# A two-layer decoder step on eight cores: when norms are flushed, how the even mixer's work is ordered, and which loads come first

**Trace summary.** One profiled execution on the slowest core, in us unless ns is written; L12 is line 12 of the kernel. 1 busy time (PEld: TensorE's weight loads), 2 busy tenths in 40 slices (PEclk: granted clock), 3 DMA queues, 4 the chain that ended last, 5 costly groups with the idle time before them and its releaser, 6 DMA issues.

```text
span 2793.5 us, 34703 instructions; the slowest of 8 cores (2779.5 to 2793.5 us)
## 1 busy us (share of the span) xinstructions
PE 2647.1 (95%) x14264; PEld 1283.3 (46%) x14264; DVE 1138.9 (41%) x1986; ACT 726.6 (26%) x1279; POOL 297.4 (11%) x409
## 2 busy tenths in 40 slices
PE   5899999988699999999789999999999999999987
PEld 1454444435344444444344444444444444444433
DVE  2322232676662422326432323237666224232554
ACT  2211101434641111115431010123224211101354
POOL 0200000002600000001320000000000000000033
PEclk8999999999899999999899999999999999999988
DMA  8132221053323221221032122211321422222112
GB/s 169 38 54 35 38 36 27 17 103 60 79 47 53 38 35 31 41 47 25 1 57 35 31 42 38 34 23 23 58 35 23 70 38 36 36 38 34 23 38 98
DMA packets 61903, 124.93 MB, mean 45 GB/s; under 512 B 8624, under 2 KB 29104, under 8 KB 61744
## 3 DMA queue, kind: packets, MB, share of 16 engines
q0 software_dynamic: 34992, 92.36, 20.5%
q1 hardware_dynamic: 26752, 30.36, 3.6%
HBM read 200.90 MB, written 15.08 MB: 77 GB/s over the span
## 4 chain that ended last, share of the span: by engine, by line
PE 88%; DVE 5%; ACT 2%; DMA 2%; POOL 2%; issue 1%; SPq 0%; POOLq 0%; DVEq 0%; ACTq 0%
PE ps L495 88%; DVE h L474 2%; POOL x L467 1%; ACT scr L458 1%; DMA x<-xT 1%; DVE scr L467 1%; DVE scr L474 1%; ACT L458 1%; DMA o_dw_p<-scr 1%; DMA ring<-wts 0%; DVE x L474 0%; DVE x L467 0%; SPq L515 0%; ACT hid L458 0%; DVE us L474 0%
## 5 line engine op out<-in xcount | busy, mean ns | idle before, releaser
L495 PE MATMUL ps<-h,ring 128*128 128x512 bf16 (+1 forms) x9120 | 1727.9, 351 | 26.1 <-DVE h L474 15.4
L495 PEld LDWEIGHTS ps<-h,ring 128*128 128x128 bf16 x9120 | 826.1, 99 | 911.0 <-issue 56.9
L458 ACT ACTIVATE scr<-ps 128x512 f32<-128x512 f32 (+1 forms) x673 | 355.2, 533 | 1554.3 <-PE ps L495 1510.0
L495 PE MATMUL ps<-hid,ring 128*128 128x512 bf16 (+1 forms) x3840 | 719.0, 349 | 23.6 <-DVE x L467 22.9
L467 DVE TENSOR_TENSOR hid<-ps,scr 128x512 bf16<-128x512 f32 (+1 forms) x440 | 269.0, 611 | 1013.7 <-PE ps L495 1007.5
L495 PEld LDWEIGHTS ps<-hid,ring 128*128 128x128 bf16 x3840 | 346.7, 98 | 394.0 <-DVE x L467 24.3
L474 DVE SCALAR_TENSOR_TENSOR x<-ps,x 128x512 f32<-128x512 f32 (+1 forms) x480 | 282.3, 607 | 260.1 <-PE ps L495 259.7
L515 POOL DMA_DIRECT2D ring<-wts x237 | 125.8, 536 | 2298.1 <-PE ps L495 2239.4
L474 DVE SCALAR_TENSOR_TENSOR h<-x,par,nrs 128x512 bf16<-128x512 f32 (+1 forms) x320 | 209.1, 696 | 109.8 <-ACT nrs L458 109.6
L458 ACT ACTIVATE h<-x 128x512 bf16<-128x512 f32 (+1 forms) x248 | 136.4, 567 | 202.2 <-DVE x L474 127.7
L467 POOL TENSOR_TENSOR x<-x,scr 128x512 f32<-128x512 f32 (+1 forms) x88 | 105.2, 1209 | 150.1 <-DVE scr L474 149.2
(11 more groups left out here) (70 smaller groups left out, 591.4 us busy)
## 6 DMA issues: line engine op xcount, KB each, us to landing
ring<-wts POOLq DMA_DIRECT2D x96, 512.0 KB, 6.2
ring<-wts POOLq DMA_DIRECT2D x68, 256.0 KB, 5.0
ring<-wts POOLq DMA_DIRECT2D x64, 224.0 KB, 4.4
x<-xT SPq DMA_DIRECT2D x32, 256.0 KB, 7.0
yT<-x SPq DMA_DIRECT2D x32, 256.0 KB, 2.2
ring<-wts POOLq DMA_DIRECT2D x8, 768.0 KB, 8.4
u_pm<-us SPq DMA_DIRECT2D x4, 544.0 KB, 4.2
uc<-u_pm SPq DMA_DIRECT2D x4, 544.0 KB, 4.2
```

Source lines behind the costliest of these rows:

```text
L458: S.op("act", lambda e: e.activation(out=out, in_=in_, func=func, **kw), reads=rd, writes=[out])
L495: ins = e.matmul(ps_ap, l, r, start=st, stop=sp)
```

**Timings so far.**

| | us |
|---|---|
| three runs | 2909.96, 2787.91, 2789.01 |
| median | 2789.01 |
| the profiled execution | 2795.07 |
| its span, slowest core (core 7) | 2793.5 |
| spans of the eight cores | 2779.5 to 2793.5 |
| TensorE busy | 2647.1 (95%) |
| VectorE busy | 1138.9 (41%) |
| ScalarE busy | 726.6 (26%) |
| GpSimd busy | 297.4 (11%) |

**Computes.**

```python
for i in range(2):                                  # D_MODEL 1024, D_FF 2816
    x = x + 0.5 * swiglu(rmsnorm(x, norm_ffn[i, 0]), w_gate_up[i, 0], w_down[i, 0])
    h = rmsnorm(x, norm_mix[i])
    if i == 0:                                      # even mixer
        xa, va, ga = split(h @ w_in_even)           # 512 + 512 + 512 columns
        pooled = trailing_mean(xa, windows=(2, 4, 8, 16)) - xa   # 4 groups of 128
        pa = group_linear(pooled, pool_proj) * pool_scale
        u = va * sigmoid(ga)
        yb = silu(layernorm(causal_depthwise_conv(u, width=31) + dw_bias))
        x = x + concat(pa, yb) @ w_out_even
    else:                                           # odd mixer
        gb, gc, xv = split(h @ w_in_odd)
        x = x + (gb * causal_depthwise_conv(gc * xv, width=3)) @ w_out_odd
    x = x + 0.5 * swiglu(rmsnorm(x, norm_ffn[i, 1]), w_gate_up[i, 1], w_down[i, 1])
    gate = sigmoid(rmsnorm(x, norm_ple[i]) @ w_ple_gate[i])      # embedding stage ("ple")
    x = x + gate * rmsnorm(p[i] @ w_ple_proj[i], norm_ple_proj[i])
y = rmsnorm(x, norm_final)
```

**Modification.**

`ensure(b)` now flushes only norms that were recorded in an earlier stage (a stage counter stands in the tag), so a norm that an embedding block records for the next stage stays in the list while the next block is computed; there it is recorded after the next block's fourth item with a delay of 4.0 us of matmul time (1.0 for the last two), and squares are issued three items late in place of one. In the even mixer each item computes gated and pooled projections of one block, with weight tiles joined. The 30-column state output is gathered in a tile of its own and stored once, in place of four stores out of scratch tiles. GpSimd subtracts the mean from its two quarters before it adds the eight held products, which are now those of block 3. At the start, all weight tiles wait for the fifth piece of block 0 of x, and then only on each other; block 1 of x waits for the second weight tile. The two masks come in a DRAM input of their own and no longer in the parameters. The first norm's sums are one matmul group for each channel group. The stage counter goes up at the head of each stage's function, not shown below.

```diff
-EVEN_ORDER = [("vg", 0), ("xa", 3), ("vg", 1), ("xa", 2), ("vg", 2), ("xa", 1), ("vg", 3), ("xa", 0)]
+EVEN_ORDER = [(0, 3), (1, 2), (2, 1), (3, 0)]
...
-            for i, (kind, j) in enumerate(EVEN_ORDER):
-                tiles.append(((kind, j), 2048 if kind == "vg" else 1024))
-                if i == 1:
+            for j, c in EVEN_ORDER:
+                tiles.append((("vgxa", j), 3072))
+                if j == 0:
...
+    O_DP = alloc("o_dp", [128, 4, 30], F32)
...
+    stage = [0]
+
     def ensure(b):
-        while any(st[0] <= b for st in pend):
+        while any(st[0] <= (stage[0] - 1, b) for st in pend):
...
-    def push_norm(b, gname, SQ, delay=2.0):
+    def push_norm(b, gname, SQ, delay=2.0, split=False, own=False):
...
-            mm_group(pb[:, 0:n], [(ONES[:, :], SQ[:, c, c0:c0 + n]) for c in range(8)])
+            (mm_split if split else mm_group)(pb[:, 0:n], [(ONES[:, :], SQ[:, c, c0:c0 + n]) for c in range(8)])
...
+        tag = (stage[0] - own, b)
+        pend.append([tag, pet[0] + delay, stats])
...
-            pend.append([b, 0.0, mk(c)])
+            pend.append([tag, 0.0, mk(c)])
...
+    W.gate = (x0_tk[4],)
     W.fill(1)
-    W.gate = (x0_tk,)
-    W.fill(2)
-    x1_tk = load_x(1, gate=(W.tk[("gu", 0, 0, 1)],), sems="x1")
-    W.gate = (x1_tk,)
+    W.gate = ()
     W.fill()
-    W.gate = ()
+    load_x(1, gate=(W.tk[("gu", 0, 0, 1)],), sems="x1")
...
-    push_norm(0, "norm_ffn00", H, delay=0.0)
+    push_norm(0, "norm_ffn00", H, delay=0.0, split=True)
...
-                        push_norm(b_, next_first, H, delay=0.0)
+                        push_norm(b_, next_first, H, delay=0.0, own=True)
...
-                ud = scratch()
-                dve_stt(ud[:, 0:30], th[:, n - 30:n], 1.0, vh[:, n - 30:n], ALU.add, ALU.mult)
-                dma("sp", d_o_dp[:, j, :], ud[:, 0:30], f"odp{j}")
+                dve_stt(O_DP[:, j, :], th[:, n - 30:n], 1.0, vh[:, n - 30:n], ALU.add, ALU.mult)
...
-            mm_group(pb[:, 0:n], [(wt[:, k, :], H[:, k, c0:c0 + n]) for k in range(8)])
+            mm_group(pb[:, 0:n], [(wt[:, k, 256:384], H[:, k, c0:c0 + n]) for k in range(8)])
...
-            kind, j = EVEN_ORDER[t]
-            S.label = "even_" + kind
-            if kind == "vg":
-                vg_item(j, b)
-            else:
-                pool_item(j, b)
-            tick(3)
+            j, c = EVEN_ORDER[t]
+            S.label = "even_vg"
+            vg_item(j, b)
+            tick(2)
             pp_run()
-            if oi >= 10 and built[0] < CWN:
+            S.label = "even_xa"
+            pool_item(c, b)
+            tick(2)
+            pp_run()
+            if oi >= 6 and built[0] < CWN:
                 build_cw("dve")
             if last[t] == oi:
-                W.done((kind, j))
-                if kind == "vg":
-                    tk = dma("sp", d_u[j * 128:(j + 1) * 128, :, :], US[j][:, :, :], f"us{j}")
-                    g0 = 8 * j
-                    dve_memset(UC[:, g0:g0 + 8, 0:4], 0.0)
-                    dma("sp", UC[:, g0:g0 + 8, 4:4 + ROWC], ucv[:, g0:g0 + 8, :], f"uc{j}", extra=(tk,))
+                W.done(("vgxa", j))
+                tk = dma("sp", d_u[j * 128:(j + 1) * 128, :, :], US[j][:, :, :], f"us{j}")
+                g0 = 8 * j
+                dve_memset(UC[:, g0:g0 + 8, 0:4], 0.0)
+                dma("sp", UC[:, g0:g0 + 8, 4:4 + ROWC], ucv[:, g0:g0 + 8, :], f"uc{j}", extra=(tk,))
+        dma("sp", d_o_dp[:, :, :], O_DP[:, :, :], "odp")
...
-        def out_item(mo, b, ks, via_act=False):
+        def out_item(mo, b, ks, hold=None):
             c0, n_ = BLOCKS[b]
             pb = bank()
             mm_group(pb[:, 0:n_], [(W.get(("oute", k))[:, mo * 128:(mo + 1) * 128], HID[:, k, c0:c0 + n_])
                                    for k in ks])
             xs = X[:, mo, c0:c0 + n_]
-            if via_act:
+            if hold is not None:
                 t = scratch()
                 act(t[:, 0:n_], pb[:, 0:n_], AF.Copy)
-                tt("pool", xs, xs, t[:, 0:n_], ALU.add)
+                hold.append((xs, t[:, 0:n_]))
             else:
                 dve_tt(xs, pb[:, 0:n_], xs, ALU.add)
 
-        pre = [(mo, b) for b in range(NB - 1) for mo in range(8)]
+        held = []
+
+        def drop(k):
+            for _ in range(k):
+                xs, t = held.pop(0)
+                tt("pool", xs, xs, t, ALU.add)
+
         ln_sub(1, "pool")
+        ln_sub(3, "pool")
         ln_sub(0, "dve")
-        NVA = 8
-        for i, (mo, b) in enumerate(pre):
-            if i == NVA:
-                ln_mul(0)
-                ln_mul(1)
-                ln_sub(3, "pool")
-                ln_sub(2, "dve")
-                ln_mul(2)
-                ln_mul(3)
-                to_time(0, "pool")
-                to_time(1, "pool")
-            out_item(mo, b, range(4), via_act=i < NVA)
+        for mo in range(8):
+            out_item(mo, NB - 2, range(4), hold=held)
+        ln_mul(0)
+        ln_mul(1)
+        ln_sub(2, "dve")
+        ln_mul(2)
+        ln_mul(3)
+        drop(4)
+        to_time(0, "pool")
+        to_time(1, "pool")
+        drop(4)
+        for b in range(NB - 2):
+            for mo in range(8):
+                out_item(mo, b, range(4))
         to_time(2, "act")
...
-                sqq.append(mo)
-                if len(sqq) > 1:
-                    square(HID, sqq.pop(0), b)
+                sqq.append((mo, b))
+                if len(sqq) > 3:
+                    square(HID, *sqq.pop(0))
                 if b == NB - 1:
                     W.done(("pleg", l, mo))
+                if b and mo == 3:
+                    push_norm(b - 1, next_g, HID, delay=4.0 if b < NB - 1 else 1.0)
                 tick()
-            while sqq:
-                square(HID, sqq.pop(0), b)
-            push_norm(b, next_g, HID, delay=8.0)
+            if b == NB - 1:
+                while sqq:
+                    square(HID, *sqq.pop(0))
+        push_norm(NB - 1, next_g, HID, delay=1.0)
```

More of the change, by code:

```diff
@@ L53 @@
 _padd("ln_bias", CG)
-_padd("cmask", 128)
-_padd("qmask", 128)
 NPAR = _pc
-EVEN_ORDER = [("vg", 0), ("xa", 3), ("vg", 1), ("xa", 2), ("vg", 2), ("xa", 1), ("vg", 3), ("xa", 0)]
+EVEN_ORDER = [(0, 3), (1, 2), (2, 1), (3, 0)]
 def weight_tile_list():
@@ L111, in pack_weights @@
             t = np.stack([w[m * 128:(m + 1) * 128, mo * 128:(mo + 1) * 128] for m in HPARTS[pi]], axis=1)
-        elif kind == "vg":
+        elif kind == "vgxa":
             j = key[1]
+            c = 3 - j
             w = inp["w_in_even"][0]
             t = np.concatenate([_kc(w[:, 512 + j * 128:512 + (j + 1) * 128]),
[L116 to L119, removed]
+                                _kc(w[:, 1024 + j * 128:1024 + (j + 1) * 128]),
+                                _kc(w[:, c * 128:(c + 1) * 128])], axis=2)
         elif kind == "pp":
@@ L171, in pack_params @@
     p[:, PCOL["sc_w"]:PCOL["sc_w"] + 24] = sc.T.reshape(8, 128, 3).transpose(1, 0, 2).reshape(128, 24)
-    i = np.arange(128)
-    p[:, PCOL["cmask"]:PCOL["cmask"] + 128] = (i[:, None] // 8 == i[None, :] // 8)
-    p[:, PCOL["qmask"]:PCOL["qmask"] + 128] = (i[:, None] % 8 == i[None, :] % 8)
     return p
@@ L349, in build_program @@
     d_cvw = nc.dram_tensor("convw", [128, CG, 40], F32, kind="ExternalInput").ap()
+    d_msk = nc.dram_tensor("masksin", [128, 256], F32, kind="ExternalInput").ap()
     d_gpr = nc.dram_tensor("gpprow", [128, 2, D], F32, kind="ExternalInput").ap()
@@ L405, in build_program @@
     ONES = alloc("ones", [128, 128], BF16)
-    CMASK = alloc("cmaskb", [128, 128], BF16)
-    QMASK = alloc("qmaskb", [128, 128], BF16)
+    MASKS = alloc("masks", [128, 256], BF16)
+    CMASK, QMASK = MASKS[:, 0:128], MASKS[:, 128:256]
     WPG = alloc("wpg", [128, 2, 256], BF16)
@@ L610, in stats @@
             box.append(rs)
-        pend.append([b, pet[0] + delay, stats])
+        tag = (stage[0] - own, b)
+        pend.append([tag, pet[0] + delay, stats])
         def mk(c):
@@ L637, in load_x @@
             return dma_group("sp", pairs, f"xsem{b}", extra=gate)
-        for c, (o_, i_) in enumerate(pairs):
-            tk = dma("sp", o_, i_, f"{sems}_{c}", extra=gate)
-        return tk
+        return [dma("sp", o_, i_, f"{sems}_{c}", extra=gate) for c, (o_, i_) in enumerate(pairs)]
     dma("sp", PAR[:, :], d_par[:, :], "psem")
@@ L673, in build_program @@
             tt("pool", H[:, c, c0:c0 + n], X[:, c, c0:c0 + n], X[:, c, c0:c0 + n], ALU.mult)
-    dve_copy(CMASK[:, :], pcol("cmask", 0, 128))
-    dve_copy(QMASK[:, :], pcol("qmask", 0, 128))
     def late_loads():
@@ L681, in late_loads @@
         dma("pool", CVW[:, :, :], d_cvw[:, :, :], "cvsem")
+        dma("pool", MASKS[:, :], d_msk[:, :], "msksem")
         dma("sp", d_o_ps[:, :, 0:7 * NS], d_stp[:, :, 8 * NS:15 * NS], "osem_a")
@@ L720, in ffn @@
     def ffn(l, f, next_g, first=False):
+        stage[0] += 1
         for pi, part in enumerate(HPARTS):
@@ L803, in build_cw @@
```

(14 more changed lines are left out.)

**Estimate beforehand.** TensorE was taken to set the end, so only its waits, and the clock that falls with them, could be won back. The terms 48 + 11 + 11 + 5 = 75 us took 2789 to 2714 us, range 2690 to 2745.

**Effect.** The edit saved 1.8% of the run time.

The changed kernel took 2738.98 us in the median, against 2789.24 us before: a ratio of 0.982, with a 95% interval of 0.9801 to 0.9839. It is 50.3 us faster, where 75 were forecast, and lies within the forecast range. The most likely case of the forecast, faster by over 2% (0.72), did not come: the ratio lies within 2%, which had 0.25.

What follows compares the result with a forecast made beforehand.

Steps and rivals of the forecast that it cites:

- the embedding stage: Embedding stages of both layers: TensorE no longer waits for squares when a norm is flushed at the next block's start; 48 us.
- The prediction's way to the other side: Embedding stages: a norm's logarithm holds ScalarE, tanh come late, the 39.6 us return as bank waits; 2780 us, no separate chance.
- The even output: Even output: GpSimd's second subtraction starts ahead of its eight additions, shortening TensorE's wait for VectorE's additions; 11 us.
- The even projections: Even projections: pairing pooling with gated matmuls evens VectorE's load, the small store frees a scratch tile; 11 us of pooled-tile waits.
- The first loads: Kernel start: 5 of the 6.8 us wait for weights won, as block 1 of x now shares the transfers.

**Why the prediction was right in its direction and short in two terms.**

**The main cause of the gain is the embedding stage, as forecast.** The prediction counted 48 us there; the two stages fell by 27.4 and 24.0 us, 51.4 together. With the embedding stage and the norm tags alone, put into the kernel before, it took 2735.8 us, a ratio of 0.9817 against 0.982 for the whole change. TensorE's waits for squares went from 39.6 us in nine waits to one of 4.4. TensorE's idle time in the two stages fell by 34.6 us; the other 16.8 are busy time (185.7 to 168.8 us), which goes with the granted clock: 0.89 in layer 0's stage before and 0.98 now. Sizing the term by the time per matmul of the next stage (0.185 us) took in both.

**Its reason was only half of the mechanism.** The prediction gave the flush at the head of the next block as what stalls. Without the flush, and nothing else changed, the kernel took 2763.2 us, against 2787 us of the kernel before beside it: 24 of the 51 us that the new flush rule and the reworked embedding stage gave together. (The sums are queued after four items of the next block, not after three as the prediction read the code.) The wait then came back in another form: 29.2 us in 27 short waits for banks, because ScalarE stood before each square for GpSimd's addition, and the next tanh behind it. With squares three items late in addition the kernel took 2732 to 2734 us, the whole gain; recording the norm after the next block's fourth item was not needed. The prediction's way to the other side had named this form (waits for banks because tanh comes late) but with another culprit, the logarithm of the norm. The late squares without the new flush rule were not tried.

**The even output was right.** 11 us were counted for GpSimd's subtraction ahead of its additions; the stage fell by 8.9 us and the long wait from 20.2 to 11.7. What remains is VectorE's six large operations, 21.0 us with two waits of 1.2 us for GpSimd among them, as the sum had assumed. The subtractions that now run beside them took 2.7 us each, where the last four had taken 1.3. No run tried this part alone.

**The even projections gained what was counted, in part by luck, and the stage behind them gave it back.** 11 us were counted as waits for pooled tiles, and the projections fell by 11.9. But on core 3 those waits fell only from 14.9 to 11.7 us and all of TensorE's idle time there from 17.0 to 11.7; the other 6.6 us are busy time (102.96 to 96.37 us), at a granted clock of 0.97 where it was 0.91, which the sum had not counted there. The pairing of items and the gathered small store were not tried apart. Behind them the convolution grew by 10.3 us. The step that failed is the sum's silence on what VectorE does at the seam. In the new order the last store of the gated input is followed at once by a clearing of 0.09 us in the memory it reads, VectorE waited 8.13 us there, and TensorE 7.6 for a square behind it. With the clearing and its load moved behind twelve convolution groups, the stage took 30.2 us again and the kernel 2725.1 us. Why the store took 8.5 us to land there and 3.7 before was not tried. In both kernels two small stores are issued just ahead of it, but in the changed one two weight tiles are issued in the 1.4 us before it, where before it was one in 1.9 us.

**The first loads were wrong in sign.** The prediction counted 5 of a 6.8 us wait for weights as won, after a deduction for sharing; the start became 14.3 us slower. The wait counted on, for the third weight tile, did go, but one of 5.0 us for the first tile, which now stands behind the fifth piece of x, took its place. Sharing was the larger effect by far: beside the weight tiles, pieces of block 1 of x took up to 22.7 us to land, where they had taken at most 7.8, and TensorE waited 19.8 us for the squares of that block. Then the scaling of that block met GpSimd's squares of later blocks, and six scalings took 8.32 us in place of 4.05. With the weights from the third tile on held until block 1 of x had landed, the kernel took 2722.6 us and the start 175.4 us, against 174.6 before the change. Even so the first loads won nothing: TensorE then waited 11.2 us for the third weight tile.

The Trainium skill, page "DMA: Bandwidth & Descriptors", section "Issuing engines are not separate DMA queues", says that transfers issued by different engines run on the same 16 DMA engines and interleave. The trace agrees: the slowest piece of x took 8.0 us to land with the later weights held back and 22.7 beside them.

With both losses undone the kernel took 2712.3 us, and 2714 were forecast. The term on the start and the missing one at the convolution are therefore nearly the whole of the shortfall. That the sum then fits so well is in part luck: the embedding stages gave 3 us more than was counted, and the up projections behind the even output 2.5 that were not counted, which make up for the first loads and for 2 us of the even output.

**What to carry to other kernels.**

When a flush or a wait is dropped, look at what stands next in the same engine's order: an instruction that needs a slow partner's result should be issued late enough that the partner is done, or it holds up work of its own engine that others want. When work is put in a new order, follow the small instructions at the seams, such as clearings of memory that a transfer still reads, since 0.09 us of work held up TensorE for 7.6. At the start, give the transfers to what the next stalled instruction needs: here weights loaded sooner made its transfers last up to 22.7 us in place of 7.8.

**What the runs showed of the hardware that was not expected.**

Six scalings on VectorE, which read two SBUF tiles, took 8.32 us while GpSimd multiplied, and 4.05 us while it did not. The Trainium skill, page "SBUF — State Buffer", section "Who interferes with whom", says that VectorE and GpSimd share one pair of ports, which one of them holds at a time. The trace agrees: each scaling took 1.39 us in place of 0.68.
